# Own and sample tokens of an eight-core decoder layer projected by plain fp32 products instead of three split ones

### What is the reference?

```python
def _layer(x, pos0, lb, hg_s0, rw_s0, rw_shift0, gla_s0, past_k, past_v, P):
    h = _rms(x, P['norm_mix_pre'])
    proj = jnp.einsum('btd,dc->btc', h, P['w_in'])
    hq, hf, hi, hg, rw, sq, sk, sv, gq, gk, gv, ga, gg = _split(proj, IN_WIDTHS)
    o_hg, hg_S = _hgrn2(hq, hf, hi, hg, lb, P['hg_norm'], hg_s0)       # q = silu(hq), gate silu(hg)
    o_rw, rw_S, rw_shift = _rwkv7(rw, ...)
    ...                                                                 # stick-breaking attention on sq, sk, sv
    o_gla, gla_S = _gla(gq, gk, gv, ga, gg, ...)                        # gate silu(gg)
    mix = jnp.concatenate([o_hg, o_rw, o_sb, o_gla], axis=-1)
    x = x + _rms(jnp.einsum('btc,cd->btd', mix, P['w_out']), P['norm_mix_post'])
    h2 = _rms(x, P['norm_ffn_pre'])
    u = jnp.square(jax.nn.relu(jnp.einsum('btd,df->btf', h2, P['w_up'])))
    x = x + _rms(jnp.einsum('btf,fd->btd', u, P['w_down']), P['norm_ffn_post'])
```

### What does the change do?

Twelve sets of columns (rr, rg, sq, hf, gk, gq, hq, hg, gg, hi, gv, sv; rg has 64 columns) get units named `own_`, up to 256 columns wide, whose weights are used as loaded. Their products for the own and sample tokens are one plain fp32 matmul for each 128 rows of h, against an unsplit copy of h that GpSimd makes. The own and sample tiles of hf (with gk), hi, gv and sv are then turned to tokens on partitions by transposes (`turn`), and their `N` jobs cover only tiles 0 to 6; `N` jobs for hg and gg are gone. The columns hf, gk, hi, gv and sv are loaded twice, once whole and once to be split. The list of jobs is reordered. Silu is applied in place by one ScalarE job behind the second gates, with the table set of logarithm and exponential loaded by hand behind it and behind the Sigmoid; the two output gates stay channels first and are multiplied in by VectorE (`la_mix`) behind the norm.

```diff
-UNITS = ("rx", "rk0", "rk1", "rv0", "rv1", "rr0", "rr1", "rg", "sk0", "sk1", "sq0", "sq1", "hf0", "hf1", "gk", "gq",
-         "hi0", "hi1", "gv0", "gv1", "hq0", "hq1", "hg0", "hg1", "gg0", "gg1", "sv0", "sv1")
+UNITS = ("rx", "rk0", "rk1", "rv0", "rv1", "own_rr", "own_rg", "sk0", "sk1", "own_sq", "own_hf", "own_gk", "own_gq",
+         "own_hq", "own_hg", "own_gg", "own_hi", "hf0", "hf1", "gk", "own_gv", "hi0", "hi1", "own_sv", "gv0", "gv1",
+         "sv0", "sv1")
 WSLOTS = 4
+
+
+def whole_weights(name):
+
+    return name.startswith("own_")
...
+    if whole_weights(name):
+        n = name[4:]
+        return [(COL[n], 64 if n == "rg" else P if n in ("gk", "gq") else 2 * P)]
...
-    def own(*units):
-        jobs.extend(("O", u) for u in units)
-
-    def tiles(name):
-        for i in (SMP,) + tuple(range(OWN, -1, -1)):
-            jobs.append(("N", name, i))
+    def own(*names):
+        jobs.extend(("O", "own_" + n) for n in names)
+
+    def turn(name):
+        jobs.extend(("turn", name, i) for i in (SMP, OWN))
+
+    def recurrence(x, name):
+        for i in (SMP, OWN, OWN - 1):
+            jobs.append(("suffix", x, i))
+        if x == 1:
+            jobs.append(("la_gates",))
+        for i in (SMP, OWN, OWN - 1):
+            jobs.append(("state", x, i))
+        for i in range(OWN - 2, -1, -1):
+            jobs.append(("suffix", x, i))
+            if i:
+                jobs.append(("N", name, i - 1))
+            jobs.append(("state", x, i))
+            if x == 1:
+                jobs.append(("la_diff", OWN - 2 - i))
+                if i < OWN - 2:
+                    jobs.append(("la_prod", OWN - 3 - i))
...
-    own("sq0", "sq1")
+    own("sq")
     jobs.extend(("ss", 1, g) for g in range(3))
-    own("hf0")
+    own("hf")
     jobs.extend(("al", 1, g) for g in range(3))
     jobs.append(("norm", 1))
-    own("hf1")
+    own("gk", "gq")
     jobs.append(("kp", 1))
+    own("hq")
     jobs.append(("exps", 1))
+    turn("hf")
+    own("hg")
     jobs.append(("fin", 1))
-    tiles("hf")
-    own("gk", "gq")
+    own("gg", "hi")
+    turn("hi")
+    jobs.extend(("N", "hf", i) for i in range(OWN - 1, -1, -1))
     jobs.append(("gates", 0))
-    for i in (SMP, OWN):
-        jobs.append(("N", "hi", i))
-    jobs.append(("suffix", 0, SMP))
-    jobs.append(("suffix", 0, OWN))
-    for i in range(OWN - 1, -1, -1):
-        jobs.append(("suffix", 0, i))
-        jobs.append(("N", "hi", i))
-        if i == OWN - 1:
-            jobs.append(("state", 0, SMP))
-            jobs.append(("state", 0, OWN))
-        jobs.append(("state", 0, i))
+    own("gv")
+    jobs.extend(("N", "hi", i) for i in (OWN - 1, OWN - 2))
+    own("sv")
+    turn("gv")
+    recurrence(0, "hi")
     jobs.extend(("ga", i) for i in range(NT + 1))
+    jobs.append(("gt",))
     jobs.append(("gates", 1))
-    for i in (SMP, OWN):
-        jobs.append(("N", "gv", i))
-    jobs.append(("suffix", 1, SMP))
-    jobs.append(("suffix", 1, OWN))
-    for i in range(OWN - 1, -1, -1):
-        jobs.append(("suffix", 1, i))
-        jobs.append(("N", "gv", i))
-        if i == OWN - 1:
-            jobs.append(("state", 1, SMP))
-            jobs.append(("state", 1, OWN))
-        jobs.append(("state", 1, i))
+    jobs.append(("silu",))
+    jobs.extend(("N", "gv", i) for i in (OWN - 1, OWN - 2))
+    recurrence(1, "gv")
+    jobs.append(("la_diff", len(LEVELS) - 1))
+    jobs.extend(("la_prod", j) for j in range(len(LEVELS) - 2, len(LEVELS) + 1))
     jobs.append(("states",))
-    own("hq0", "hq1")
-    jobs.extend(("N", n, i) for n in ("hg", "gg") for i in (OWN, SMP))
-    jobs.append(("gt",))
     jobs.append(("rwown",))
+    turn("sv")
+    jobs.extend(("N", "sv", i) for i in (OWN - 1, OWN - 2))
     jobs.extend(("bo", a) for a in range(2))
     jobs.extend(("rgate", a) for a in range(2))
-
-    jobs.append(("la_gates",))
-    for n, i in enumerate((SMP,) + tuple(range(OWN, -1, -1))):
-        jobs.append(("N", "sv", i))
-        if n < len(LEVELS):
-            jobs.append(("la_diff", n))
-        if n >= 1:
-            jobs.append(("la_prod", n - 1))
...
+        w_whole = at(WREG, WSLOTS, KD, 2 * P)
...
+            pool.wait_ge(S("x_norm"), 3)
+            pool.tensor_copy(h_own, xr[:, :, TOK - OWP:TOK]).then_inc(S("h_own"), 1)
...
+                s = u % WSLOTS
+                dst = w_whole[:, s, :, 0:w] if whole_weights(UNITS[u]) else w_raw[:, s, 1, :, c:c + w]
...
                     u, w = UNITS.index(job[1]), unit_width(job[1])
-                    c = slice(TOK - OWP, TOK)
-                    for k in range(KD):
-                        ins = three(pe, bank[0:w, 0:OWP], w_in[:, u % WSLOTS, 0, k, 0:w], w_in[:, u % WSLOTS, 1, k, 0:w],
-                                    h_hi[:, k, c], h_lo[:, k, c], k == 0, k == KD - 1)
+                    pe.wait_ge(S("h_own"), 1)
+                    for a in range(-(-w // P)):
+                        r = min(P, w - a * P)
+                        for k in range(KD):
+                            ins = pe.matmul(own_half(bank, a)[0:r], w_whole[:, u % WSLOTS, k, a * P:a * P + r],
+                                            h_own[:, k, :], start=(k == 0), stop=(k == KD - 1), skip_group_check=True)
+                    ins.then_inc(S("ring_ps"), 1)
+                elif kind == "turn":
+                    _, name, i = job
+                    r, c0 = rows(i), P * (i == SMP)
+                    for of in ("own_" + name,) + (("own_gk",) if name == "hf" else ()):
+                        pe.wait_ge(S("ring_act"), evictions("act", RING_AT[("O", of)]))
+                    parts = [turned_from(name)[:, a, c0:c0 + r] for a in range(2)]
+                    if name == "hf":
+                        parts.append(gkT[:, c0:c0 + r])
+                    for a, part in enumerate(parts):
+                        ins = pe.transpose(bank[0:r, a * P:(a + 1) * P], part, ident)
                     ins.then_inc(S("ring_ps"), 1)
                 elif kind == "N":
...
+        SPLIT_AT = {"rx": ("rk1",), "rk0": ("rv0",), "rk1": ("rv1",), "own_rr": ("sk0",), "own_rg": ("sk1",),
+                    "own_gg": ("hf0",), "own_hi": ("hf1", "gk"), "hi0": ("gv0",), "gv0": ("sv0", "sv1")}
+        SPLIT_IN_GATES = (("hi0", "hi1"), ("gv1",))
+
         def stage_b_vector(dve):
             step = chain(dve, "dve")
             for n, job in enumerate(STAGE_B):
                 kind = job[0]
                 for u in job_units(job):
-                    if first_job[u] == n and u + 2 < len(UNITS):
-                        split_w_in(dve, u + 2)
+                    if first_job[u] == n:
+                        for name in SPLIT_AT.get(UNITS[u], ()):
+                            split_w_in(dve, UNITS.index(name))
...
                     dve.tensor_scalar(gate_tmp(x), gate_logits(x), -40.0, None, ALU.max).then_inc(S("la_clip"), 1)
+                    for name in SPLIT_IN_GATES[x]:
+                        split_w_in(dve, UNITS.index(name))
                     dve.wait_ge(S("la_l"), x + 1)
...
+                elif kind == "silu":
+                    act.wait_ge(S("ring_act"), evictions("act", RING_AT[("O", "own_gg")]))
+                    act.activation(q3[:, 0:2, :], q3[:, 0:2, :], ACT.Silu)
+                    act.activation(gateT, gateT, ACT.Silu).then_inc(S("silu"), 1)
+                    act.preload_act_table_set(LOG_EXP)
...
                     act.activation(rgP[0:64, 0:ROWN], rgP[0:64, 0:ROWN], ACT.Sigmoid).then_inc(S("rw_sg"), 1)
+                    act.preload_act_table_set(LOG_EXP)
...
+            elif kind == "la_mix":
+                z = item[1]
+                r = (P, NS)[z]
+                dve.wait_ge(S("la_tp"), z + 1)
+                src = ps[:, 6 + z, 0:4 * r].rearrange("p (a t) -> p a t", a=4)
+                for c, a, norm in ((0, 0, "hg_norm"), (6, 2, "gla_norm")):
+                    ins = dve.scalar_tensor_tensor(mixT[:, c:c + 2, z * P:z * P + r], src[:, a:a + 2], par_of(norm),
+                                                   gateT[:, a:a + 2, z * P:z * P + r], ALU.mult, ALU.mult)
+                ins.then_inc(S("la_mix"), 1)
...
-                dve.wait_ge(S("la_v"), z + 1)
-                step(dve.tensor_tensor(la_on[0:r, :].rearrange("p (x c) -> p x c", x=2),
-                                       ps[0:r, 6 + z, :].rearrange("p (x c) -> p x c", x=2), gateN[0:r, :, z, :],
-                                       ALU.mult))
                 dve.wait_ge(S("la_rs"), z + 1)
                 dve.tensor_tensor(la_on[0:r, :].rearrange("p (h e) -> p h e", e=HD),
-                                  la_on[0:r, :].rearrange("p (h e) -> p h e", e=HD),
+                                  ps[0:r, 6 + z, :].rearrange("p (h e) -> p h e", e=HD),
...
```

More of the change, by code:

```diff
@@ L68, in unit_columns @@
         return [(COL["rx"], 64), (COL["ga"], 16)]
-    if name == "rg":
-        return [(COL["rg"], 64)]
-    if name in ("gk", "gq"):
+    if whole_weights(name):
+        n = name[4:]
```

(98 more changed lines are left out.)

### What did one profiled run look like?

The page is one execution under the profiler, slowest core; times in us unless marked ns, Lnnn a source line. Parts: engine busy times, 40 slices in busy tenths (PEclk is TensorE's granted clock), DMA queues, the critical chain, the costliest instruction groups (busy, mean ns, idle before and its releaser), DMA issues.

```text
span 764.2 us, 11613 instructions; the slowest of 8 cores (748.8 to 764.2 us)
## 1 busy us (share of the span) xinstructions
PE 679.5 (89%) x5000; PEld 617.7 (81%) x5000; DVE 295.6 (39%) x593; ACT 188.8 (25%) x425; POOL 60.5 (8%) x78
## 2 busy tenths in 40 slices
PE   2479999999798987898999989999989788999996
PEld 1269999879778887797887877788879687999995
DVE  1993342950240303464645463653442135110003
ACT  2433123551041311233111133433322112110001
POOL 2532130000011100003000001100000000000000
PEclk9769999989989999797998799999989589999998
DMA  8502133300400204404000000000006489999100
GB/s 246 111 1 56 28 73 81 82 1 1 111 1 1 56 1 111 132 1 145 3 1 1 2 29 1 1 1 1 2 1 184 176 255 316 322 336 369 69 1 30
DMA packets 51586, 63.75 MB, mean 83 GB/s; under 512 B 4680, under 2 KB 35920, under 8 KB 51152
## 3 DMA queue, kind: packets, MB, share of 16 engines
q1 hardware_dynamic: 50960, 60.26, 26.1%
q0 software_dynamic: 288, 2.10, 0.7%
q10 hardware_dynamic: 288, 0.66, 0.3%
HBM read 61.38 MB, written 1.63 MB: 82 GB/s over the span
## 4 chain that ended last, share of the span: by engine, by line
PE 77%; DVE 12%; DMA 4%; ACT 3%; issue 2%; POOL 0%; SPq 0%; DVEq 0%; ACTq 0%
PE ps L590 9%; PE ps L592 9%; PE ps L591 9%; PE ps L2026 8%; PE ps L2012 7%; PE ps L1175 6%; PE ps L1190 6%; DVE buffer L517 2%; DMA buffer<-in_w_in 2%; PE ps L1984 2%; PE ps L1150 2%; DMA buffer<-in_xT 2%; PE ps L1411 2%; PE ps L722 1%; DVE w_in_split L585 1%
## 5 line engine op out<-in xcount | busy, mean ns | idle before, releaser
L590 PE MATMUL ps<-w_in_split,h_hi 128*128 128x256 f32 (+3 forms) x320 | 99.7, 312 | 8.4 <-DVE w_in_split L585 8.4
L591 PE MATMUL ps<-w_in_split,h_hi 128*128 128x256 f32 (+3 forms) x320 | 97.5, 305 | 0.0
L592 PE MATMUL ps<-w_in_split,h_lo 128*128 128x256 f32 (+3 forms) x320 | 97.4, 304 | 0.0
L590 PE MATMUL ps<-h_hi,w_in_split 128*128 128x344 f32 (+3 forms) x256 | 80.5, 315 | 10.7 <-DVE h_lo L539 10.3
L592 PE MATMUL ps<-h_hi,w_in_split 128*128 128x344 f32 (+3 forms) x256 | 79.7, 312 | 0.0
L591 PE MATMUL ps<-h_lo,w_in_split 128*128 128x344 f32 (+3 forms) x256 | 79.6, 312 | 0.0
L908 ACT ACTIVATE buffer<-ps 128x128 f32<-128x128 f32 (+10 forms) x111 | 35.1, 340 | 179.4 <-PE ps L592 161.9
L590 PEld LDWEIGHTS ps<-w_in_split,h_hi 128*128 128x128 f32 (+1 forms) x320 | 57.4, 179 | 12.2 <-DVE w_in_split L585 8.6
L1190 PE MATMUL ps<-buffer 128*128 128x128 f32 (+1 forms) x400 | 59.1, 286 | 2.2 <-DVE buffer L1301 2.2
L590 PEld LDWEIGHTS ps<-h_hi,w_in_split 128*128 128x128 f32 (+2 forms) x256 | 48.7, 190 | 15.2 <-issue 11.0
L592 PEld LDWEIGHTS ps<-w_in_split,h_lo 128*128 128x128 f32 (+1 forms) x320 | 57.4, 179 | 3.0 <-issue 0.8
(11 more groups left out here) (279 smaller groups left out, 941.1 us busy)
## 6 DMA issues: line engine op xcount, KB each, us to landing
buffer<-in_w_up SPq DMA_DIRECT2D x8, 2048.0 KB, 25.8
buffer<-in_w_down SPq DMA_DIRECT2D x8, 2048.0 KB, 26.5
buffer<-in_w_in SPq DMA_DIRECT2D x26, 512.0 KB, 5.2
buffer<-in_xT SPq DMA_DIRECT2D x3, 1376.0 KB, 15.6
buffer<-in_w_out SPq DMA_DIRECT2D x2, 2048.0 KB, 15.1
buffer<-in_const_c SPq DMA_DIRECT2D x1, 1408.0 KB, 6.4
buffer<-in_xT SPq DMA_DIRECT2D x1, 544.0 KB, 5.8
out_y<-buffer SPq DMA_DIRECT2D x2, 272.0 KB, 2.1
```

The lines of the kernel that those rows point to most:

```text
L590: pe.matmul(out, a_hi, b_hi, start=first, stop=False)
L591: pe.matmul(out, a_hi, b_lo, start=False, stop=False)
L592: return pe.matmul(out, a_lo, b_hi, start=False, stop=last)
```

### How fast was the old version?

| what | us |
|---|---|
| median of three runs | 762.09 |
| profiled execution, its own time | 765.94 |
| its span, slowest core (all cores 748.8 to 764.2) | 764.2 |
| PE / PEld busy | 679.5 / 617.7 |
| DVE / ACT / POOL busy | 295.6 / 188.8 / 60.5 |
| chain that ended last: PE, DVE, DMA, ACT | 77%, 12%, 4%, 3% |
| chain on the three split matmuls, L590, L591, L592 | 9% each |

### What was predicted before the run?

The prediction took TensorE to bound the projection stage. From 762 us it took off 23 us of TensorE work and added 2 us of waits, giving 741 us, between 729 and 753.

### Faster or slower?

The edit saved 3.7% of the run time.

| | before | after |
|---|---|---|
| time, median of four runs, us | 763.1 | 735.56 |
| ratio to before, 95% interval | | 0.9631 (0.9598 to 0.9663) |
| span of the slowest core in the profile | 764.2 | 734.3 |
| spans of the other cores | 748.8 to 761.4 | 724.0 to 730.8 |

The account below looks back on a forecast made before the run.

Parts of the forecast that it names:

- about even: In the mixer, ScalarE and VectorE trade work, with a net effect of about zero.
- the sum of waits: All waits together, those that go and those that the new loads and order bring: 2 us more.
- The price of plain against split: Own products in the projection stage: a plain fp32 product costs 0.23 us, a split one 0.33; 39 us added, 29 removed.
- The tiles with tokens on partitions: Projection stage: eight samples cost as much as 128; removing own and sample tiles saves 8 us for hf, 28 for others.
- Nearly all on the path: Projection stage: TensorE's work falls by 23 us, and nearly all of that comes off the kernel's time.
- The late waits, for hg and sv: Projection stage: TensorE's late waits for these two column sets go, about 8 us.
- The three late slots: Projection stage: loads for hi, gk and the second half of gv come late, each stalling TensorE for 4 to 8 us.
- The strongest way to the other side: Wide loads lag own jobs; late slots and a held gates chain give back 26 us: 765 us; slower had chance 0.03.

### Why was the prediction right: TensorE's work, its price, and the order that let it count?

The forecast was 741 us (729 to 753), faster with 0.93. Measured were 735.56 us for 763.1. The cause is less TensorE work: 26.5 us of the 28.8 that the projection stage lost, in the mean of the eight cores' timelines. Waits gave 2.4. Behind the stage, where the forecast had "about even", the kernel took 411.9 us for 409.7, which is within the spread of the cores. The number came out well although the sum of waits missed, and although the saved work counted nearly whole only together with a new order that the forecast gave no price. The granted clock is no rival cause: behind its first 12 us the stage has 18.8 us at half clock before and 18.3 after, in the mean of the cores.

**The price of plain against split.** The forecast took the cost of a matmul from the distance of starts, or from the busy time of a dense group divided by its records, and not from the duration of one: a split product of 138 columns as 3 x 0.111 us, a plain one as two records of 0.116. The own products of the kernel after took 40.6 us where 39 was forecast. With each plain product issued as three fp32r matmuls of the same shape (128 columns of h stood in for the weights, so the projections were not computed, only paid for), the own products took 56.8 us, the stage 10.0 us more, and the kernel 751.1 us, 13 more by the ratios. The durations of the records, 0.28 us for each of them in either form, overlap and would have misled. The Trainium skill (TensorE: Matmul & The Clock Gate, LDWEIGHTS (loading the stationary operand)) gives a weight load as columns / 1.2 in ns, 107 for 128 columns; this case's starts, 0.111 us apart with only 138 columns to stream, agree. The Trainium skill (FP8 and Floating Point Precision, TensorE Precision Notes) also counts four passes for true fp32; by that page, 4 x 138 columns at 2.4 GHz would be an estimated 0.230 us, and 0.245 was measured on the page of the profile, 0.241 in the timelines.

**The tiles with tokens on partitions.** Forecast was that eight sample tokens cost as much as 128, and that the own and sample tiles give 36 us. They gave 38.8: 23.0 for the samples, where the forecast's own terms make 18, and 15.8 for the own tiles, where they make 18 too. The samples were mis-sized: 24 x 0.174 + 5 x 24 x 0.117 = 18 us holds at full clock only, and before, 46 of their 144 matmuls, in the mean of the cores, ran at half clock. (The 0.16 us that the forecast took for 384 columns, half of a figure at half clock, measured 0.174, which is less than 1 us in the sum.) Windows of before, core 1 (stretch and length in us; busy us of PE, PEld, DVE, ACT and POOL; granted clock; DMA share; GB/s): behind a wait of 4.68 us that ends at 208.85 stands the sample tile of hi, at 0.50 of 2.4 GHz.

```profile
208.80:213.80 5.00, 4.95 (x24) 3.16 (x25) 1.22 (x1) 3.72 (x2) 0.00 (x0) 0.50 0.11 30
```

A wait of 3.67 us ends at 303.59, and then the clock is 0.50 for 5.9 us, which takes in the own tile of hg and the first of its sample matmuls:

```profile
294.00:303.50 9.50, 5.92 (x50) 5.72 (x50) 3.86 (x5) 2.45 (x4) 0.00 (x0) 0.96 0.84 212
303.60:309.50 5.90, 5.90 (x28) 5.57 (x29) 3.54 (x4) 0.39 (x1) 0.00 (x0) 0.50 0.04 12
309.60:312.00 2.40, 2.40 (x22) 1.79 (x21) 0.00 (x0) 0.00 (x0) 0.00 (x0) 1.00 0.00 0
```

The sample tile of hf had no wait ahead of it. On five of the eight cores the clock fell there all the same, with TensorE busy throughout the microseconds before. On core 1 it was at 0.50 from 156.0 to 162.8:

```profile
150.00:156.00 6.00, 6.00 (x40) 4.84 (x40) 5.06 (x8) 2.31 (x5) 0.00 (x0) 1.00 0.33 88
156.00:162.80 6.80, 6.80 (x29) 4.70 (x29) 3.56 (x4) 5.74 (x9) 0.00 (x0) 0.50 0.00 0
```

After, no core has such a stretch without a wait ahead of it. What lowered the clock here is open.

The own tiles gave less than their own cost, since more of the tiles that stayed ran at half clock: 58 of 672 matmuls after, 13 of 816 before. With 1.4 us more from the split own products (30.4 for 29), 1.6 more for the plain ones and 0.9 less for transposes, TensorE's saving is 26.5 for the 23 forecast.

**"Nearly all on the path".** The forecast had the saved TensorE work come off the time nearly whole. This held for the change as a whole, and not for the work taken by itself, which the forecast did not see; to that extent its number was lucky. With seven eighths of the sample work left out of the kernel before, 19.6 us of TensorE time, the kernel gained 8 us and its stage 5.9: waits grew by 5.1 us and unchanged tiles, many at half clock behind the waits, by 6.9. With the tiles of hi and gv also projected one tile ahead of their use, it gained 21 us, and half of the sample work counted where it had been a third. What the change adds is an order in which no state product waits for the eviction of the tile just projected, and in which own products and transposes stand behind the first gates and elsewhere between the tiles. With the first of these, the look-ahead, undone in the kernel after, it took 742.3 us, 4 more by the ratios, and its stage 7.5 us more. How much the other moves of the order give was not tried, so that they let the work count is argued and not shown.

**Waits, forecast at 2 us more, fell by 2.4.** The mis-sized step is the sum of waits. It left out the 12 waits of 0.57 us behind ScalarE, which go with the look-ahead (7.7 us behind ScalarE before, 1.5 after). Of its own terms two were too large. The late waits, for hg and sv, which were to give back about 8 us, measured 2.1 and 3.0 in the mean of the cores. The three late slots, forecast at 4 to 8 us each, did all stall TensorE, but only hi as long as that: 2.6 us ahead of hf, 7.7 ahead of hi and 2.6 ahead of gv on the slowest core, 2.4, 5.6 and 2.6 in the mean. The waits for split weights rose from 6.4 to 11.1 us in the mean, in spite of 12 splits fewer. The gv one is no load, as the chain on core 6 shows: VectorE does the splits (L608, L610) behind the clip of the gates (L921).

```profile
260.89 0.76 DVE buffer L921
261.65 0.61 DVE w_in_split L608
...
262.29 1.24 DVE w_in_split L610
```

With hi's weights loaded early into another buffer the stage was 5.4 us shorter.

**The strongest way to the other side**, 765 us, was above all that wide loads can't feed the own products. Seven own units of the kernel after, sq, hf, gk, gq, hq, hg and gg, with small matmuls between, run in this window of core 6, and TensorE is never idle, with DMA at 197 GB/s:

```profile
140.00:168.00 28.00, 28.00 (x212) 25.61 (x211) 14.35 (x22) 16.09 (x28) 0.31 (x1) 1.00 0.78 197
```

**Silu and the tables.** ScalarE has 11 table loads of 1.28 us for 9. The two around the Sigmoid stand in the chain that was followed back, but TensorE had no wait there:

```profile
301.16 1.28 ACT L1120 ACT_TABLE_LOAD   x1
...
302.79 1.28 ACT L1121 ACT_TABLE_LOAD   x1
```

One load does stand ahead of a wait. The change moves the mixer's gates (`la_gates`) from ahead of the sv tiles into the recurrence of gv, and on every core a state product there waits 2.28 or 2.29 us for VectorE. The chain on core 6 leads back from it to a table load at L1642, for the set that the load behind Silu had already put in:

```profile
273.34 1.28 ACT L1642
...
274.63 0.55 ACT buffer L1644
...
275.21 0.65 ACT buffer L1646
...
276.49 1.28 DVE buffer L1539 x6
...
279.24 0.58 ACT buffer L1106
...
280.37 0.70 PE ps L764 x2
```

The forecast had no term for this wait; all waits for VectorE's other work came to 3.7 us before and 3.0 after. What leaving out that load, or placing these gates elsewhere, would give was not tried.

### What carries over to other kernels?

Price a matmul by the distance of starts in a stream of its own shape: here three fp32r matmuls of 138 columns cost 0.33 us and one plain fp32 product 0.24. A matmul with 8 stationary columns costs as much as one with 128 (0.117 us either way with 256 moving columns at full clock), so a tile of few tokens is dear as the stationary operand; here it went to the moving side, beside the 128 own tokens. When TensorE work is taken away ahead of a chain of load, split and gates, count on part of it coming back as waiting and as work at half clock, and look for waits that a new order can take out in the same change: here the look-ahead raised the part of the saved sample work that counted from a third to half.

### What did the runs show of the hardware that was not expected?

Short waits can cost more than their length. In the kernel after, the 7.67 us ahead of hi and 2.63 us ahead of gv are each followed by tiles at lower clock; core 6, from the first gv tile on, has the clock at 0.50 for 5.4 us (starts 0.21 us apart, for 0.117 at full clock): its 25 matmuls would have taken 2.9 us, so the wait of 2.63 cost about 2.5 more, an estimate from these figures. Not every such wait does: behind the one of 2.29 us that ends at 280.37 on the same core the clock stays at 1.00. And the clock also fell without a wait, as above at hf in the kernel before.

```profile
263.60:269.00 5.40, 5.39 (x25) 5.40 (x26) 4.76 (x5) 4.08 (x5) 2.07 (x2) 0.50 0.01 3
280.40:285.00 4.60, 4.60 (x37) 4.50 (x37) 2.45 (x17) 1.39 (x6) 0.46 (x1) 1.00 0.01 4
```

The Trainium skill (TensorE: Matmul & The Clock Gate, What's actually happening) has the same two levels, 1.2 and 2.4 GHz, and the windows of 0.50 and 1.00 shown here are these two. Leaving out the 19.6 us of sample matmuls from the kernel before cost 6.9 us in matmuls that nobody touched, which is more than the 5.1 us by which the waits grew.
